# Values four units later in a dilated attention over past keys, with the maximum over partitions one tile later in its queue

## The chip, the cores and the metric

The kernel runs as one program on one core of a Trainium2 chip. The metric is the time of one execution in microseconds (us). The engines are PE (TensorE; PEld is its weight load), DVE (VectorE), ACT (ScalarE), POOL (GpSimd) and SP (SyncE, which here only starts transfers). Transfers that SP starts and gathers that POOL starts run on the same 16 DMA engines.

## The reference, cut to what matters

The program is a two-layer decoder trunk for a prompt of 512 tokens and for 8 sample sequences with 8 new tokens each. The change touches one stage of the second layer: the sample sequences attend, with 16 heads of 64, over a window of past keys and values at three dilations, and the three results are mixed by their softmax denominators:

```python
def _dilated_gather(q, k_all, v_all, q_idx, d, span):
    idx = q_idx[:, None] - d * jnp.arange(span + 1)[None, :]
    ...
    m = jnp.max(s, axis=-1)
    pr = jnp.exp(s - m[..., None])
    den = jnp.sum(pr, axis=-1)
    o = jnp.einsum('nqhk,nqkhd->nqhd', pr, vg.astype(f32)) / den[..., None]
    return m, den, o
...
stats = [_dilated_gather(q, k_all, v_all, q_idx, d, w // d) for w, d in DIL_PAIRS]
y = _mix_branches(stats)
```

DIL_PAIRS is (128,1), (512,4), (2048,16). The mix is the same as one softmax over all keys of the window, with the logarithm of how many of the three groups hold a key added to its score. The kernel does that, over the 1280 past keys of a sequence that belong to a group.

## The kernel before

**The stage.** `attend_past` does this stage, and, with other parameters, the paged attention of the first layer (the "FoX stage"). In the dilated call a sequence has nt = 10 tiles of 128 past keys (DILT) and all 8 sequences 80 (NT_). A K tile or a V tile holds 128 rows of 16 heads, 512 KB. A tile is two units (TU = 2) of 8 heads each, so a sequence has nu = 20 units and the stage N = 160. The first six tiles of a sequence are gathered rows (`gathered=6`): POOL starts an indirect DMA for each (L2583). The other four are plain loads that SP starts (L2586). KR = 4 buffers hold K tiles, VR = 8 hold V tiles, and no V tile is there when the stage begins (`V_home` is empty).

**The loop.** PE, ACT and DVE each run a loop over steps i. On PE, step i does `turn(i)` (four transposes of unit i, L1328), `products(i - 2)` (scores of unit i - 2 from halves KH and KL, L1339 to L1341), and, when i - VLAG is 3 modulo 4, `values` of the four units that end with i - VLAG (L1370). VLAG is nu + LEAD. With the last four units of a sequence go the new tokens' values (L1376) and the denominator (L1382). ACT copies the transposed unit to f16 (KH, L1410), DVE subtracts to get the rest (KL, L1430); three PSUM banks (NT) hold transposed units, so PE can be three units ahead of DVE. DVE also adds the bias to each four units of scores (`half`, L1439) and takes their maximum (L1444).

**Between a sequence's scores and its values** stands a chain over four engines. The last scores of sequence s are made in step 20s + 21. DVE then forms the maximum of each partition (cmx, L1455 and L1459); POOL takes the maximum over partitions (amx, `reduce_max`, L1276); DVE subtracts it from the scores in three parts (`less`, L1464); ACT exponentiates the parts (L1415); PE may then start `values` of sequence s (L1370), which before stands in step 20s + 23. DVE and ACT do `less` and the exponent inside their own loops, in steps 20s + 22 to 20s + 25, so what stands behind a `less` there waits with it.

**The queues.** POOL and SP each walk over t, from 4 to 89. At t each asks for K tile t, which waits until K tile t - 4 has been transposed (turn of unit 2t - 7), and for V tile t - BEHIND, which waits until V tile t - BEHIND - 8 is used; POOL does the gathered tiles and SP the plain ones. `reduce_max(s)` is in POOL's queue ahead of K tile 10s + 14. Before the walk POOL asks for V tiles 0 to 5 and SP for 6 and 7. BEHIND is 10. K tiles 0 to 3 are asked for earlier, during the prompt's attention. For the last sequence, V tiles 78 and 79 go into K buffers.

Of the kernel before, what the change touches and what calls it, by code (L numbers as in the profile page):

```python
# [28 lines left out]
DILT = 10  # L29
# [133 lines left out]
def build_trunk(nc, I, O):  # L163
# [31 lines left out]
    def sb(scope, name, shape, dt=F32):  # L195
        count[0] += 1
        return scope.enter_context(nc.sbuf_tensor(f"{name}_{count[0]}", shape, dt))
# [984 lines left out]
    def attend_past(nt, E, TU, KR, VR, LEAD, chunk0, Q, KNEW, VNEW, load_k, load_v, bias_of, new_bias_of, K_home, k_in, V_home=(), v_first=(), LANDED=16, V_LANDED=16, gathered=None):  # L1182
        QB, QH, QL = Q
# [13 lines left out]
        VLAG = nu + LEAD  # L1197
# [4 lines left out]
        with ExitStack() as sc:  # L1202
# [20 lines left out]
            def used_up_to(t):  # L1223
                return ((t + 1) * TU + SG - 1) // SG
# [3 lines left out]
            def is_direct(t):  # L1228
                return gathered is not None and t % nt >= gathered
# [7 lines left out]
            def k_landed(t):  # L1237
                if gathered is None:
                    return k_in[t % KR], LANDED * (t // KR + 1)
                return (k_direct if is_direct(t) else k_in)[t % KR], 16 * same_before(t, KR)  # L1240

            def v_home(t):


                x = t - LAST
                if VR <= x < VR + KR:
                    if gathered:
                        return K[x - VR], k_direct[x - VR], 16 * (sum(is_direct(u) for u in range(x - VR, NT_, KR)) + 1)
                    return K[x - VR], k_in[x - VR], LANDED * (NT_ // KR + 1)
                if gathered:  # L1250
                    return V[t % VR], (v_direct if is_direct(t) else v_in)[t % VR], 16 * same_before(t, VR)
                if x >= VR + KR:
                    t -= VR + KR
                    if x in late:
                        return V[t % VR], late[x], LANDED
                    return V[t % VR], v_in[t % VR], V_LANDED * (t // VR + 2)
                return V[t % VR], v_in[t % VR], V_LANDED * (t // VR + 1)

            def take_v(eng, t):
                x = t - LAST  # L1260
                if VR <= x < VR + KR:
                    eng.wait_ge(kt_ok, (NT_ - KR + x - VR + 1) * TU)
                elif x >= VR + KR:
                    eng.wait_ge(v_used, used_up_to(t - VR - KR))
                elif t >= VR:
                    eng.wait_ge(v_used, used_up_to(t - VR))
                dst, landed, _ = v_home(t)
                load_v(eng, t, dst, landed)

            def take_k(eng, t):  # L1270
                eng.wait_ge(kt_ok, (t - KR + 1) * TU)
                load_k(eng, t, K[t % KR], k_landed(t)[0])

            def reduce_max(pool, s):
                pool.wait_ge(cmx_ok, 2 * s + 2)
                nc.gpsimd.partition_all_reduce(amx[:, s % 2, :], cmx[:, s % 2, :], P, RMAX).then_inc(amx_ok, 1)  # L1276

            BEHIND = VR + KR - 2

            with nc.Block() as block:  # L1280
                @block.sync
                def _(sp):
                    if gathered:
                        for t in range(gathered, VR):
                            take_v(sp, t)
                        for t in range(KR, NT_ + BEHIND):
                            if t < NT_ and is_direct(t):
                                take_k(sp, t)
                            if t - BEHIND >= VR and is_direct(t - BEHIND):
                                take_v(sp, t - BEHIND)  # L1290
                        return
                    for t in range(KR, NT_):
                        take_k(sp, t)
                    for x in range(VR, nt):
                        if x < VR + KR or x in late:
                            take_v(sp, LAST + x)

                @block.gpsimd
                def _(pool):
                    if gathered:  # L1300
                        for t in range(min(VR, gathered)):
                            take_v(pool, t)
                        for t in range(KR, NT_ + BEHIND):
                            s, x = divmod(t - nt - KR, nt)
                            if x == 0 and s >= 0:
                                reduce_max(pool, s)
                            if t < NT_ and not is_direct(t):
                                take_k(pool, t)
                            if t - BEHIND >= VR and not is_direct(t - BEHIND):
                                take_v(pool, t - BEHIND)  # L1310
                        return
                    for t in range(NT_):
                        if t % nt == VR - 1:
                            reduce_max(pool, t // nt)
                        x = t - LAST
                        if t >= len(V_home) and (x < VR or (x >= VR + KR and x not in late)):
                            take_v(pool, t)
# [223 lines left out]
    def fox(decay):  # L1541
        with ExitStack() as outer:
# [161 lines left out]
            def bias_of(vs, t0, n):  # L1704
                v = decay[:, vs, :, t0:t0 + n].rearrange("p h t -> p t h")
                return v.unsqueeze(3).to_broadcast([P, n, 8, 8])
            attend_past(PAGES // 2, 1, 2, 4, 8, 2, 4, (QB, QH, QL), KNEW, VNEW, load_k, load_v, bias_of,
                        lambda s: nbias[:, s, :, :], K_home, k_in, V_home, v_first, LANDED=32)

# [852 lines left out]
    def dilated():  # L2562
        with ExitStack() as outer:
            odd_consts = sb(outer, "odd_consts", [P, width(at_od)])
            R = {k: odd_consts[:, o:o + n] for k, (o, n) in at_od.items()}
            QB, QH, QL = [sb(outer, n, [P, 2 * NSEQ, 4, 16], dt) for n, dt in (("QBd", F32), ("QHd", F16), ("QLd", F16))]
            KNEW = sb(outer, "KNEWd", [P, 8, NDEC])
            VNEW = sb(outer, "VNEWd", [P, D])
# [6 lines left out]
            def load_tile(name):  # L2575

                rows = I[name][0].rearrange("b w h d -> (b w) (h d)")

                def load(eng, n, dst, done):
                    seq, tile = divmod(n, DILT)  # L2580
                    if tile < 6:
                        at = bass.IndirectOffsetOnAxis(ap=old_rows[:, 6 * seq + tile:6 * seq + tile + 1], axis=0)
                        nc.gpsimd.indirect_dma_start(dst[:, :], None, rows, at, bounds_check=NSEQ * WIN - 1, oob_is_err=False).then_inc(done, 16)  # L2583
                    else:
                        first = seq * WIN + 1536 + (tile - 6) * P
                        eng.dma_start(dst[:, :], rows[first:first + P, :]).then_inc(done, 16)  # L2586
                return load
            load_k, load_v = load_tile("state_dil_k"), load_tile("state_dil_v")
# [7 lines left out]
            with ExitStack() as sc:  # L2596
# [72 lines left out]
                def stores(sp, a_out, d_out):  # L2669
# [13 lines left out]
                PT = [spare[:, 0:26 * P].rearrange("p (h t q) -> p h t q", h=2, t=13), sb(sc, "PTd", [P, 2, 13, P])]  # L2683
                attend_prompt(8, qkT[:, 0:8, :], qkT[:, 8:16, :], vrows, 0, lambda h, n: R["lc_prompt"][:, NPR - n:NPR], sc, S, PT, out_room=all_stored, on_sp=all_stored, on_pool=first_reads)

            attend_past(DILT, 2, 2, 4, 8, 0, 0, (QB, QH, QL), KNEW, VNEW, load_k, load_v,
                        lambda s, t0, n: R["lc_past"].rearrange("p (t q) -> p t q", t=DILT)[:, t0:t0 + n, :].unsqueeze(2).to_broadcast([P, n, 16, 8]),
                        lambda s: R["lc_new"][0:NDEC, 8 * s:8 * s + 8].unsqueeze(1).to_broadcast([NDEC, 16, 8]), K_home, k_in, gathered=6)

# [44 lines left out]
    with top:  # L2734
        with ExitStack() as even:
            decay = sb(even, "decay", [P, NSEQ, 8, PAGES])
            recycling(load_and_turn)(decay)
            recycling(fox)(decay)
        recycling(rwkv)()
        recycling(mlp)(UP0, DOWN0, 1)  # L2740
        recycling(dilated)()
        recycling(project_mixed)(ODOUT, 2)
        recycling(mlp)(UP1, DOWN1, 3)
        recycling(add_and_store)()
# [34 lines left out]
```

## Time and profile before

| what | us |
|---|---|
| median of three runs | 2640.57 (2637.73 to 2644.23) |
| the profiled execution | 2637.62 |
| its span in the trace | 2635.8 |
| the stage, first transpose to the step behind it | 1821.3 to 2133.7 |

The profiled execution is 2.95 us under the median. The span is from the first to the last instruction. In the views a time is the start in us from the beginning of the span, followed by the duration; "[3.44 <-ACT ST L1415]" says that the engine had been idle for 3.44 us and that ACT's instruction of line 1415, which writes ST, ended that. "issue" stands for a wait that no event in the trace explains. In a table by stretches PEclk is TensorE's granted clock as a share of 2.4 GHz (0.50 is 1.2 GHz), and DMA share the busy share of the 16 DMA engines.

### The profile page before, as it was taken

The page shows a single profiled execution, that of the slowest core. Times are in us where ns is not written, and L with a number is a line of the kernel's source. Part 1 is how long each engine was busy: PE and PEld are TensorE (multiplying, and loading weights), DVE is VectorE, ACT ScalarE, POOL GpSimd, SP SyncE. Part 2 cuts the span into 40 slices and gives each one's busy share as a digit, 9 for nine tenths or more (in the row PEclk, how much of TensorE's full clock was granted, in tenths as well). Part 3 has the DMA queues.
Part 4 walks back from the last instruction along what each step waited for, and adds up shares of the span by engine and source line. Part 5 has one row for each costly group of instructions (what it writes and reads, how often), then busy time and mean ns, then how long its engine had stood idle before and what let it go on. Part 6 is the DMA issues. An engine that isn't in the chain of part 4 may idle for free. (4 is left out here: it accounts for less than half of the span.)

```text
span 2635.8 us, 63510 instructions
## 1 busy us (share of the span) xinstructions
PE 2271.2 (86%) x26373; PEld 1753.4 (67%) x26373; DVE 1434.1 (54%) x2318; ACT 868.3 (33%) x1577; POOL 401.3 (15%) x452
## 2 busy tenths in 40 slices
PE   6788888887977997799999979998878776999998
PEld 3565777776746873567777757655666654777776
DVE  2436777775565546655422265566656657453323
ACT  2335444442241222343322131155333323333222
POOL 2003233332000000111100000034233310111000
PEclk8899989998977997899999989999788888999999
DMA  7423899997350025223323224443778731332331
GB/s 242 116 77 120 293 350 350 374 344 259 89 193 18 4 68 160 64 65 88 88 85 88 86 81 137 143 144 113 239 262 301 289 97 35 94 88 80 89 89 60
DMA packets 306665, 392.65 MB, mean 149 GB/s; under 512 B 23680, under 2 KB 224714, under 8 KB 306404
## 3 DMA queue, kind: packets, MB, share of 16 engines
q1 hardware_dynamic: 273988, 272.74, 32.5%
q0 software_dynamic: 32416, 116.15, 12.4%
q8 instruction: 198, 3.24, 0.5%
q14 instruction: 63, 0.52, 0.1%
HBM read 378.13 MB, written 10.70 MB: 148 GB/s over the span
## 5 line engine op out<-in xcount | busy, mean ns | idle before, releaser
L837 PE MATMUL bank<-yT,WH 128*128 128x288 f16 x3200 | 533.1, 290 | 45.9 <-DVE yT L691 34.6
L837 PEld LDWEIGHTS bank<-yT,WH 128*128 128x128 f16 x3200 | 314.5, 99 | 144.6 <-issue 48.4
L901 DVE SCALAR_TENSOR_TENSOR WL<-wring,WH 128x1024 f16<-128x1024 f32 x194 | 255.7, 1322 | 257.6 <-ACT WH L881 257.5
L1430 DVE TENSOR_TENSOR KL<-bank,KH 128x512 f16<-128x512 f32 x416 | 275.8, 686 | 187.7 <-ACT KH L1410 147.0
L1410 ACT CAST KH<-bank 128x512 f16<-128x512 f32 x416 | 238.4, 585 | 369.2 <-PE bank L1328 347.8
L837 PE MATMUL bank<-uT,WH 128*128 128x288 f16 x2048 | 338.2, 288 | 10.6 <-DVE WL L901 10.6
L837 PE MATMUL bank<-yT,WL 128*128 128x288 f16 x1600 | 331.5, 289 | 0.0
L881 ACT ACTIVATE WH<-wring 128x1024 f16<-128x1024 f32 x194 | 203.5, 1054 | 267.4 <-PE bank L837 221.4
L837 PEld LDWEIGHTS bank<-uT,WH 128*128 128x128 f16 x2048 | 201.7, 99 | 63.3 <-DVE WL L901 11.3
L837 PE MATMUL bank<-uT,WL 128*128 128x288 f16 x1024 | 210.8, 288 | 0.0
L837 PE MATMUL bank<-hT,WH 128*128 128x288 f16 x960 | 163.1, 294 | 29.4 <-DVE hT L728 18.8
L837 PEld LDWEIGHTS bank<-yT,WL 128*128 128x128 f16 x1600 | 158.5, 99 | 42.0
L1370 PE MATMUL bank<-vslot,ST 128*16 128x128 f32 x2720 | 116.5, 307 | 38.6 <-ACT ST L1415 25.4
L1339 PE MATMUL bank<-QH,KH 128*128 128x16 f16 x1024 | 106.8, 172 | 37.9 <-DVE KL L1430 25.2
L837 PEld LDWEIGHTS bank<-hT,WH 128*128 128x128 f16 x960 | 95.8, 100 | 57.0 <-DVE WL L901 30.5
L1328 PE MATMUL bank<-cst,vTd 128*128 128x128 f32 x640 | 121.5, 320 | 6.4 <-PEq L1045 2.0
L1339 PEld LDWEIGHTS bank<-QH,KH 128*128 128x128 f16 x1024 | 88.7, 98 | 52.4 <-DVE KL L1430 33.5
L1572 POOL DMA_INDIRECT vslot<-in_cache_fox_v,vrow_of x91 | 94.2, 1036 | 163.4 <-PE bank L1370 141.9
L837 PEld LDWEIGHTS bank<-uT,WL 128*128 128x128 f16 x1024 | 100.9, 99 | 26.1
L955 POOL TENSOR_TENSOR uT<-qa,uT 128x288 f32 x64 | 54.5, 852 | 406.3 <-ACT uT L949 406.3
L1370 PEld LDWEIGHTS bank<-vslot,ST 128*16 128x16 f32 x2720 | 77.0, 107 | 56.1 <-ACT ST L1415 26.1
L958 DVE TENSOR_SCALAR rd<-bank 128x288 f32<-128x288 f32 x64 | 29.3, 458 | 148.1 <-PE bank L837 148.1
(459 smaller groups left out, 4024.8 us busy)
## 6 DMA issues: line engine op xcount, KB each, us to landing
wring<-in_ada_w SPq DMA_DIRECT2D x96, 512.0 KB, 4.8
yT<-in_cache_fox_k SPq DMA_DIRECT2D x128, 256.0 KB
krows<-in_cache_fox_k SPq DMA_DIRECT2D x128, 256.0 KB
wring<-in_mlp_up SPq DMA_DIRECT2D x64, 512.0 KB, 4.1
wring<-in_mlp_down SPq DMA_DIRECT2D x64, 512.0 KB, 4.0
vTd<-in_state_dil_k SPq DMA_DIRECT2D x32, 512.0 KB
vslot<-in_state_dil_v SPq DMA_DIRECT2D x30, 512.0 KB
wring<-in_ev_w_in SPq DMA_DIRECT2D x26, 512.0 KB, 3.8
```

What stands on the lines that cost most here:

```text
L837: last = nc.tensor.matmul(bank[b + h][:, 0:HALF], w[s % 2][:, c, :], x[:, s % parts * KC + c, h * HALF:(h + 1) * HALF], start=(s % parts = ...
L881: nc.scalar.mul(WH[s % 2][:, :, :], w[:, :, :], WSCALE).then_inc(high_ok, 1)
L901: nc.vector.scalar_tensor_tensor(WL[s % 2][:, :, :], w[:, :, :], WSCALE, WH[s % 2][:, :, :], ALU.mult, ALU.subtract).then_inc(w_free, 1)
L955: nc.gpsimd.tensor_tensor(chunk_at(rest, oc, 0, HALF), qa[:, :], chunk_at(high, oc, 0, HALF), ALU.subtract).then_inc(rest_a, 1)
L958: nc.vector.tensor_scalar(rd[:, :], ps[:, 0:HALF], 0.0, 0.5 / WSCALE, ALU.max, ALU.mult).then_inc(relu_d, 1)
L1328: last = nc.tensor.transpose(b[:, j * P:(j + 1) * P], K[t % KR][:, 512 * part + j * P:512 * part + (j + 1) * P], ident)
L1339: nc.tensor.matmul(o, KH[i][:, jc], QH[:, v, j, :], start=True, stop=False)
L1370: last = nc.tensor.matmul(o[32 * j:32 * j + 16, 256 * e:256 * e + P], st[:, u, 16 * j:16 * j + 16], rows[:, 512 * part + j * P:512 * part ...
L1410: nc.scalar.copy(KH[i][:, :], turned[n % NT][:, :]).then_inc(hi_out, 1)
L1430: nc.vector.tensor_tensor(KL[i][:, :], turned[n % NT][:, :], KH[i][:, :], ALU.subtract).then_inc(lo_out, 1)
L1572: nc.gpsimd.indirect_dma_start(dst[:, :], None, v_rows, bass.IndirectOffsetOnAxis(ap=vrow_of[:, n:n + 1], axis=0), bounds_check=320 * PAGE ...
```

## The change

LEAD goes from 0 to 4 in the dilated call, so VLAG goes from 20 to 24: `values` of a sequence begins in step 20s + 27 and the loops run to step 184 in place of 180. BEHIND gets another formula, (VLAG - 6) // 2 + 1, which is 10 as before. `reduce_max(s)` goes to t = 10s + 15, behind the asks for K tile 10s + 14 and V tile 10s + 4. The first eight V tiles are no longer asked for ahead of the walk but two at a time inside it: V 0 and 1 behind K 4, V 2 and 3 behind K 5, V 4 and 5 at t = 6 (POOL), V 6 and 7 behind K 7 (SP). The FoX call takes the other branch of the queues and keeps its LEAD of 2.

```diff
--- before.py
+++ after.py
@@ -1275,17 +1275,23 @@
                 pool.wait_ge(cmx_ok, 2 * s + 2)
                 nc.gpsimd.partition_all_reduce(amx[:, s % 2, :], cmx[:, s % 2, :], P, RMAX).then_inc(amx_ok, 1)
 
-            BEHIND = VR + KR - 2
+            BEHIND = (VLAG - 6) // 2 + 1
+
+            def first_v(t):
+
+                at = len(V_home) + 2 * (t - KR)
+                return range(at, min(at + 2, VR))
 
             with nc.Block() as block:
                 @block.sync
                 def _(sp):
                     if gathered:
-                        for t in range(gathered, VR):
-                            take_v(sp, t)
                         for t in range(KR, NT_ + BEHIND):
                             if t < NT_ and is_direct(t):
                                 take_k(sp, t)
+                            for v in first_v(t):
+                                if is_direct(v):
+                                    take_v(sp, v)
                             if t - BEHIND >= VR and is_direct(t - BEHIND):
                                 take_v(sp, t - BEHIND)
                         return
@@ -1298,14 +1304,15 @@
                 @block.gpsimd
                 def _(pool):
                     if gathered:
-                        for t in range(min(VR, gathered)):
-                            take_v(pool, t)
                         for t in range(KR, NT_ + BEHIND):
-                            s, x = divmod(t - nt - KR, nt)
+                            s, x = divmod(t - nt - 5, nt)
                             if x == 0 and s >= 0:
                                 reduce_max(pool, s)
                             if t < NT_ and not is_direct(t):
                                 take_k(pool, t)
+                            for v in first_v(t):
+                                if not is_direct(v):
+                                    take_v(pool, v)
                             if t - BEHIND >= VR and not is_direct(t - BEHIND):
                                 take_v(pool, t - BEHIND)
                         return
@@ -2683,7 +2690,7 @@
                 PT = [spare[:, 0:26 * P].rearrange("p (h t q) -> p h t q", h=2, t=13), sb(sc, "PTd", [P, 2, 13, P])]
                 attend_prompt(8, qkT[:, 0:8, :], qkT[:, 8:16, :], vrows, 0, lambda h, n: R["lc_prompt"][:, NPR - n:NPR], sc, S, PT, out_room=all_stored, on_sp=all_stored, on_pool=first_reads)
 
-            attend_past(DILT, 2, 2, 4, 8, 0, 0, (QB, QH, QL), KNEW, VNEW, load_k, load_v,
+            attend_past(DILT, 2, 2, 4, 8, 4, 0, (QB, QH, QL), KNEW, VNEW, load_k, load_v,
                         lambda s, t0, n: R["lc_past"].rearrange("p (t q) -> p t q", t=DILT)[:, t0:t0 + n, :].unsqueeze(2).to_broadcast([P, n, 16, 8]),
                         lambda s: R["lc_new"][0:NDEC, 8 * s:8 * s + 8].unsqueeze(1).to_broadcast([NDEC, 16, 8]), K_home, k_in, gathered=6)
```

## Rows read from the trace of the kernel before

**Rows 1.** Busy time by stretch: a middle sequence and the last.
```profile
core 0: us, PE busy (x) PEld busy (x) DVE busy (x) ACT busy (x) POOL busy (x), PEclk, DMA share, GB/s
...
1969.00:2006.30 37.30, 29.55 (x528) 24.23 (x528) 23.69 (x43) 13.08 (x23) 13.09 (x13) 0.86 0.79 283
...
2080.80:2113.90 33.10, 25.07 (x488) 21.35 (x488) 22.49 (x40) 10.64 (x19) 9.11 (x9) 0.83 0.76 282
```

**Rows 2.** Waits of PE in 1821 to 2126 us: total, times, longest.
```profile
PE bank L1370 <- ACT ST L1415: 25.4, 8, 3.8
PE bank L1370 <- issue: 9.8, 28, 1.0
PE bank L1339 <- DVE KL L1430: 8.8, 11, 1.3
```

**Rows 3.** Timeline of all engines at one maximum over partitions, start us first.
```profile
2006.34 0.71 POOL L1276 PARTITION_ALL_REDUCE amx<-cmx  x1 [6.84 <-DVE cmx L1459]
...
2007.20 1.46 POOL L2583 DMA_INDIRECT vTd<-in_state_dil_k,old_rows  x1 [0.16 <-issue]
...
2007.80 0.63 ACT L1415 ACTIVATE ST<-ST 128x512 f32<-128x512 f32 x1 [2.42 <-DVE ST L1464]
...
2008.48 0.84 PE L1370 MATMUL bank<-vslot,ST 128*16 128x128 f32 x12 [3.44 <-ACT ST L1415]
```

**Rows 4.** Busy time by stretches of 3 us round the wait before that.
```profile
1970.00:1973.00 3.00, 1.76 (x32) 1.17 (x32) 1.72 (x3) 0.63 (x1) 2.41 (x2) 0.50 0.27 34
1973.00:1976.00 3.00, 3.00 (x38) 2.80 (x35) 0.20 (x1) 0.81 (x2) 1.98 (x2) 0.50 0.92 310
...
1988.00:1991.00 3.00, 2.12 (x34) 1.05 (x34) 2.11 (x4) 0.59 (x1) 2.16 (x3) 1.00 1.03 376
...
2006.00:2009.00 3.00, 0.52 (x12) 0.43 (x16) 2.73 (x5) 0.63 (x1) 2.20 (x3) 0.72 0.00 0
```

**Rows 5.** Timeline of PE behind the same wait: transposes of a unit, values of four.
```profile
1975.61 1.09 PE L1328 MATMUL bank<-cst,vTd 128*128 128x128 f32 x4
...
1978.01 1.07 PE L1370 MATMUL bank<-vslot,ST 128*16 128x128 f32 x32
...
1980.64 0.64 PE L1328 MATMUL bank<-cst,vTd 128*128 128x128 f32 x4
...
1981.42 0.64 PE L1328 MATMUL bank<-cst,vTd 128*128 128x128 f32 x4
```

**Rows 6.** Waits of PE in the earlier FoX stage, 290 to 634 us.
```profile
PE bank L1339 <- DVE KL L1430: 23.6, 27, 1.8
PE bank L1339 <- issue: 9.5, 20, 1.1
...
PE bank L1370 <- ACT ST L1415: 3.3, 1, 3.3
```

**Rows 7.** Busy time of one FoX sequence.
```profile
388.00:436.00 48.00, 39.23 (x799) 34.46 (x800) 36.12 (x61) 20.62 (x36) 17.12 (x19) 0.93 0.96 350
```

**Rows 8.** Busy time in a stretch of the first steps.
```profile
1830.00:1833.00 3.00, 0.89 (x11) 0.45 (x11) 0.58 (x1) 0.00 (x0) 1.87 (x2) 0.50 1.03 407
```

**Rows 9.** Timeline of POOL: its first K ask in the stage, first and last maximum.
```profile
1829.88 0.99 POOL L2583 DMA_INDIRECT vTd<-in_state_dil_k,old_rows  x1 [0.30 <-issue]
...
1857.24 0.72 POOL L1276 PARTITION_ALL_REDUCE amx<-cmx  x1 [7.18 <-PE bank L1328]
...
2113.90 0.71 POOL L1276 PARTITION_ALL_REDUCE amx<-cmx  x1 [15.02 <-DVE cmx L1459]
```

**Rows 10.** Timeline of PE: the tile that POOL's first K ask brings.
```profile
1836.40 0.90 PE L1328 MATMUL bank<-cst,vTd 128*128 128x128 f32 x3 [0.92 <-DMA vTd<-in_state_dil_k,old_rows]
```

**Rows 11.** Timeline of PE: values of the last sequence.
```profile
2116.05 3.62 PE L1370 MATMUL bank<-vslot,ST 128*16 128x128 f32 x64 [3.74 <-ACT ST L1415]
2121.08 0.63 PE L1370 MATMUL bank<-vslot,ST 128*16 128x128 f32 x16 [1.41 <-DMA vslot<-in_state_dil_v,old_rows]
```


## The prediction

> **What bounds the kernel now.** I read the tables by stretches first: the change touches one stage of 312.4 us (1821.3 to 2133.7), so only that stage can move. In a middle sequence of 37.3 us no engine is full [rows 1]: PE is busy 29.55 us, DVE 23.69, POOL 13.09, and the DMA engines 0.79 of the time, 29.5 us. The granted clock is 0.86, so PE spends about a quarter of the sequence at 1.2 GHz. Then I read PE's waits over the stage [rows 2]. The largest by far is 25.4 us in eight waits: PE stands before the values (L1370) until ACT has exponentiated (L1415). There are eight sequences, so this is one wait each. The timeline of one such place [rows 3] shows the chain: POOL's maximum starts at 2006.34, ACT's exponent at 2007.80, and PE's values at 2008.48 after 3.44 us of nothing.
>
> The table in 3 us stretches [rows 4] shows two consequences. First, the DMA engines run dry: share 0.00 in 2006 to 2009, although they are at 1.03 in 1988 to 1991, because K tiles are asked for only when PE has transposed older ones, and POOL's ask for K tile 10s + 14 stands behind the maximum (it goes out at 2007.20 [rows 3], 0.15 us after the maximum ends). Second, behind the wait that ends at 1971, PE works 1970 to 1976 at 0.50, that is 1.2 GHz, 4.76 us of busy time [rows 4]. A unit's transposes then take 1.09 us, against 0.64 a little later [rows 5].
>
> **The values four units later.** The chain's last link before PE is the exponent in ACT's step 20s + 23; PE meets its result in step 23 before and in step 27 after. It needs 2008.48 - 2006.34 = 2.14 us from the maximum's start [rows 3], and four steps of PE are at least 4 x 0.8 us (two units' transposes start 0.78 us apart when nothing holds them [rows 5]) plus the postponed values of the sequence before, 1.07 us [rows 5], plus the new tokens' part. So this wait goes, for sequences 0 to 6. For sequence 7 see the tail. Of 25.4 us the last is 3.74 [rows 11], so 25.4 - 3.74 = 21.7 us go.
>
> The clock: if PE no longer stands still, the work behind the wait runs at 2.4 GHz. The ratio is 0.64/1.09 = 0.59 [rows 5], so 4.76 us [rows 4] become 2.8: 1.96 us a sequence, 7 x 1.96 = 13.7 us. The lower bound is zero, if other short waits keep the clock down.
>
> What is late next is DVE. The chain, three subtractions (`less`), the normalisation (now in the same steps) and the units' own subtractions crowd in steps 21 to 27, and PE can be only three units ahead. The nearest row is the FoX stage, the same function with LEAD 2 [rows 6]: its wait on the exponent occurs once (3.3 us, at its end), but PE waits 23.6 us for KL, 2.95 for each of eight sequences, against 8.8/8 = 1.1 in our stage now [rows 2]. So the knot may cost up to 1.85 us a sequence; nothing, if PE's own work covers it. Ours has twice the heads' new-token work on PE in those steps, so I take a third, 0.6: 7 x 0.6 = 4.2 us lost.
>
> The Trainium skill, page "TensorE: Matmul & The Clock Gate", section "A second HAM failure mode: psum-queue depth-cycling", speaks against the clock's return: short, frequent idling between groups that rotate through PSUM banks made the clock swing without any long wait. By it the 13.7 us would be 0. The FoX row has a clock of 0.93 with many short waits [rows 7], so here I side with the row.
>
> Work removed or added: none. PE, DVE and ACT execute the same instructions; the four more loop steps only reorder them. V buffers come free four units later. V tile v is asked for behind the turn of unit 2v + 13 and its buffer is used up in step 2v + 11 at the latest, earlier on the same engine, so no ask waits longer; the data is needed in step 2v + 27 rather than 2v + 23. BEHIND stays 10. Cost nothing; the cover is those two units, and if it went, K asks behind the V ask would wait too.
>
> **The maximum one tile later.** POOL asks for K 10s + 14 and V 10s + 4 before it waits for cmx. Their two gathers are about 1 us each [rows 9], and POOL now stands idle for 6.84 us ahead of the maximum [rows 3], so they fit there if the turn of unit 20s + 21 comes 2.6 us ahead of it; between the two stand the second unit's scores, the new tokens' scores and DVE's six instructions on them, so I take it that they fit. The gain is that the dry spell of the DMA [rows 4] is shortened; it is within the terms above, since PE hardly ever waited for K. Bounded from the other side: if POOL is late, each maximum is later by at most the two gathers, 2.6 us with gaps, which the 4 steps of cover still hide. I count nothing.
>
> **The first V tiles.** POOL's first K ask goes out at 1829.88, after six V gathers [rows 9]; its tile ends a wait of 0.92 us at 1836.40 [rows 10]. That wait goes. But in 1830 to 1833 PE is busy only 0.89 of 3 us with the DMA at 1.03 [rows 8], waiting for "issue", and POOL and SP still ask for nearly the same bytes in the first 12 us. Upper bound: eight steps from 1821.3 to 1836.4, 15.1 us, at 0.8 us plus a start of 1.5 would save 7; lower bound 0.9. I take 2, near the row of the K wait. The Trainium skill, page "DMA: Bandwidth & Descriptors", section "Issuing engines are not separate DMA queues", says that transfers from all issuers share the 16 engines; by it alone, reordering the asks gains 0 here.
>
> **The tail.** In step 163 PE now has the values that end sequence 6 while the last chain runs, so part of the 3.74 us goes; V tile 74 is asked for before the last maximum, which takes away some of the 1.41 us wait [rows 11]. Against that, V 76 to 79 are asked for only when those values are done. Bounds 0 and 3.74 + 1.41 = 5.2; I take the middle, 2.5.
>
> **Sum.** 21.7 + 13.7 - 4.2 + 2 + 2.5 = 35.7 us off the profiled 2637.62, so 2601.9; the median of runs lies 2.95 higher, which gives 2604.9, rounded 2605.
>
> **Rivals.** All are on the median's scale.
> - *Down to the DMA's pace.* The dry spell fills and the sequences run at the transfers' speed: 29.5 us of transfers at the FoX share of 0.96 [rows 7] is 30.7 us; the last sequence 0.76 x 33.1/0.96 = 26.2. The seven maxima to maxima take 2113.90 - 1857.24 = 256.7 us now [rows 9], then 6 x 30.7 + 26.2 = 210.4: 46.3 off, with start and tail 50.8, so 2590. For it: DVE needs 23.7 us and PE, at 2.4 GHz throughout, 29.55 x 0.86 = 25.4 [rows 1]; against it: the same DVE knot.
> - *Only the knot moves, the clock stays.* 21.7 - 7 x 1.85 + 0.9 + 0 = 9.6 off: 2631. For it, the KL waits of FoX and the skill's rule; against, FoX's clock.
> - *Slower: code arrives late.* With the DMA full throughout, PE waits for "issue". In 1988 to 1991, at a DMA share of 1.03, PE lost 0.88 of 3 us [rows 4]; over all 37.3 us that is 10.9 us a sequence. At present the largest group of such waits has 9.8 us in eight sequences, 1.2 each [rows 2], so up to 9.7 more, by seven 68: at most 2605 + 68 = 2673. It decides from 35.7/7 = 5.1 us a sequence upward. Against it: FoX at a share of 0.96 has 9.5 us in its largest such group over eight longer sequences [rows 6].
> - *The change does nothing,* because the wait reappears in front of step 27: 2641. Slack of over 2 us speaks against it.
>
> **How the numbers follow.** Forecast 0.58 (its own range 2596 to 2616), DMA's pace 0.20, knot without clock 0.12, nothing 0.05, late code 0.05. About 0.3%, 8 us, is what a measurement of this kernel tells from no change. Faster by more: 0.58 + 0.20 + 0.12 = 0.90; within: 0.05; slower: 0.05. The range runs from 2587, a little under the DMA's pace, to 2629, up to the edge of the knot case, and leaves some 0.2 out.
>
> **What would show it.** Right: the wait PE <- ACT ST in the stage falls from 25.4 to under 4 us; the stretch from maximum to maximum is 32 to 34 us; the clock in it is over 0.93; KL waits rise from 8.8 to between 9 and 22; the DMA share in it is near 0.9 and no 3 us stretch has 0.00; K tile 10s + 14 is asked for before the maximum. Wrong: a clock still at 0.86 (knot case), "issue" waits that double (late code), or waits for vTd from the DMA of over 10 us in the stage (DMA's pace).

## The result and the profile after

| what | before | after |
|---|---|---|
| median, us | 2642.40 (six runs, 2637.73 to 2646.18) | 2623.64 (six runs, 2618.47 to 2631.19) |
| profiled execution, us | 2637.62 | 2627.43 |
| ratio of the times | | 0.9931, 95% interval 0.9909 to 0.9952 |

The change saves 0.69% of 2642.4 us, which is 18.2 us (interval 13 to 24). The forecast was 35.7 us: the sign came as forecast, the size is half. In after.py the lines of the stage stand 7 higher: transposes are L1335, scores L1346 to L1348, values L1377, KL L1437, the gathers L2590; L1276 is the same.

The two profiled executions differ by only 10.2 us, because they reach the stage at different times: its first transpose stands at 1821.3 us before and at 1832.2 after, although nothing ahead of it was changed. Over the 16 profiles of this study, whose kernels all have the same code ahead of the stage, that moment lies anywhere from 1814.9 to 1838.0: in the four without LEAD 4 up to 1824.6, in the twelve with it from 1819.4 up. The mean is 1820.8 in the four and 1828.4 in the twelve, and the kernel after, run a second time (`again` below), reached the stage at 1834.8. What makes it differ I didn't find. Behind the stage all 16 profiles take 506 to 509 us. With both LEAD 4 and the moved maximum the whole times below fall by about as much as the stage or more, which speaks against a cost of the change ahead of it. I read the stage alone, in three parts: **A** from its first transpose to the first maximum over partitions, **B** from there to the last maximum, **C** from there to the end of the last transposes. Before, they take 35.9, 256.7 and 14.2 us; after, 37.9, 229.2 and 18.0. All the gain is in B, and some is given back at both ends.

The table by stretches of the kernel after has B as a whole, a middle sequence and the last (columns as in [rows 1]):

```profile
1870.08:2099.23 229.15, 193.12 (x3600) 161.46 (x3604) 162.74 (x288) 88.98 (x157) 84.69 (x85) 0.89 0.86 302
...
1969.70:2004.50 34.80, 28.73 (x529) 24.00 (x528) 23.61 (x42) 13.04 (x23) 12.65 (x14) 0.89 0.88 304
...
2071.50:2099.20 27.70, 23.93 (x525) 20.73 (x526) 22.32 (x40) 11.09 (x20) 8.07 (x8) 0.93 0.87 315
```

The same view of before gives for B:

```profile
1857.24:2113.90 256.66, 203.07 (x3656) 166.51 (x3656) 163.52 (x291) 89.43 (x157) 85.81 (x85) 0.85 0.77 275
```

Against [rows 1], the middle sequence takes 34.8 us in place of 37.3 and the last 27.7 in place of 33.1. The number to look at is PE's idle time in B, length less busy: 53.6 us before, 36.0 after. The DMA share went from 0.77 to 0.86.

PE's waits after, between 1870 and 2100 us (answering to [rows 2]), from the view of waits:

```profile
PE bank L1346 <- DVE KL L1437: 18.0, 17, 5.5
PE bank L1377 <- issue: 7.1, 24, 0.4
...
PE bank L1335 <- DMA vTd<-in_state_dil_k,old_rows: 0.5, 1, 0.5
```

The wait on the exponent (values, ACT ST) is no longer among them; in B it had 21.6 us. KL's has grown to 18.0, of which 5.5 is one wait at the first maximum (3.4 of it lie ahead of B). The table in 3 us stretches, one stretch for the least DMA share of any between 1872 and 2097, and one that holds the third maximum, at 1934.66 (answering to [rows 4]):

```profile
1878.00:1881.00 3.00, 3.00 (x77) 2.82 (x77) 2.26 (x4) 2.34 (x4) 0.00 (x0) 1.00 0.37 98
...
1932.42:1935.42 3.00, 3.00 (x48) 2.73 (x50) 2.48 (x8) 1.17 (x2) 1.97 (x3) 0.50 0.81 250
```

No stretch is dry any more (0.37 is the least; in stretches of the same length between 1860 and 2111, before has four of 0.00). But PE still works whole stretches at 0.50, that is at 1.2 GHz, with no long wait in front of them: the view of waits has for PE in the 13 us from 1920 to 1933 only

```profile
PE bank L1346 <- issue: 1.0, 2, 0.5
PE bank L1377 <- issue: 0.3, 1, 0.3
PE bank L1348 <- issue: 0.3, 1, 0.3
```

The timeline of POOL after, at the third maximum, s = 2 (answering to [rows 3]):

```profile
1931.71 0.99 POOL L2590 DMA_INDIRECT vTd<-in_state_dil_k,old_rows  x1 [2.20 <-PE bank L1335]
1933.00 0.99 POOL L2590 DMA_INDIRECT vslot<-in_state_dil_v,old_rows  x1 [0.30 <-issue]
1934.66 0.71 POOL L1276 PARTITION_ALL_REDUCE amx<-cmx  x1 [0.67 <-PE bank L1335]
```

K tile 10s + 14 and V tile 10s + 4 now go out ahead of the maximum of sequence s, as the diff says, and the maximum still starts 0.10 us after DVE's last instruction on cmx. That holds for all but the first.

### The profile page after: what moved, and what is told of

Its sections match the earlier page's. It is cut to its first block and busy times, and to the rows that moved or that the text cites. A ratio compares the mean times of both kernels' runs of the same rounds, so it can differ in the third digit from the quotient of the medians.

```text
span 2625.7 us, 63510 instructions
## 1 busy us (share of the span) xinstructions
PE 2274.1 (87%) x26373; PEld 1758.6 (67%) x26373; DVE 1435.2 (55%) x2318; ACT 867.6 (33%) x1577; POOL 400.1 (15%) x452
## 5 line engine op out<-in xcount | busy, mean ns | idle before, releaser
L837 PE MATMUL bank<-yT,WH 128*128 128x288 f16 x3200 | 533.8, 290 | 45.9 <-DVE yT L691 34.7
L1437 DVE TENSOR_TENSOR KL<-bank,KH 128x512 f16<-128x512 f32 x416 | 276.0, 687 | 159.2 <-ACT KH L1417 121.8
L1346 PE MATMUL bank<-QH,KH 128*128 128x16 f16 x1024 | 106.1, 172 | 32.2 <-DVE KL L1437 23.9
L1377 PE MATMUL bank<-vslot,ST 128*16 128x128 f32 x2720 | 118.3, 310 | 13.2 <-issue 7.1
L1335 PE MATMUL bank<-cst,vTd 128*128 128x128 f32 x640 | 117.0, 311 | 7.5 <-issue 4.0
L1346 PEld LDWEIGHTS bank<-QH,KH 128*128 128x128 f16 x1024 | 88.5, 98 | 45.2 <-DVE KL L1437 30.9
L1347 PE MATMUL bank<-QL,KH 128*128 128x16 f16 x1024 | 103.5, 170 | 2.8 <-issue 2.7
```

The costliest lines, as they stand in the source:

```text
L837: last = nc.tensor.matmul(bank[b + h][:, 0:HALF], w[s % 2][:, c, :], x[:, s % parts * KC + c, h * HALF:(h + 1) * HALF], start=(s % parts = ...
L1335: last = nc.tensor.transpose(b[:, j * P:(j + 1) * P], K[t % KR][:, 512 * part + j * P:512 * part + (j + 1) * P], ident)
L1346: nc.tensor.matmul(o, KH[i][:, jc], QH[:, v, j, :], start=True, stop=False)
L1347: nc.tensor.matmul(o, KH[i][:, jc], QL[:, v, j, :], start=False, stop=False)
L1377: last = nc.tensor.matmul(o[32 * j:32 * j + 16, 256 * e:256 * e + P], st[:, u, 16 * j:16 * j + 16], rows[:, 512 * part + j * P:512 * part ...
L1437: nc.vector.tensor_tensor(KL[i][:, :], turned[n % NT][:, :], KH[i][:, :], ALU.subtract).then_inc(lo_out, 1)
```

## The experiments

**How they are compared.** A ratio over the whole program is known to some 0.2 to 0.45% either way, 6 to 12 us, which can't part two terms of a few us. So each kernel is also read by parts, from one profile. One execution's PE busy time in B scatters by several us (197.0 to 203.1 for the same code below), so only means over several kernels are used for it. Waits are sums of the groups in B, in us; a wait that starts ahead of B is counted whole, which adds some 3 us to KL where the first maximum is late and not made early.

| kernel | A | B | C | PE idle in B | clock in B | DMA share in B | ST / KL / DMA K waits | ratio, 95% interval |
|---|---|---|---|---|---|---|---|---|
| before | 35.9 | 256.7 | 14.2 | 53.6 | 0.85 | 0.77 | 21.6 / 7.0 / 1.5 | 1 |
| control | 37.3 | 258.2 | 13.6 | 61.2 | 0.90 | 0.76 | 25.0 / 10.5 / 3.6 | one run |
| first_v_only | 36.0 | 257.0 | 15.7 | 56.1 | 0.86 | 0.76 | 24.9 / 7.1 / 2.3 | 0.9984 (0.9962 to 1.0007) |
| reduce_only | 38.6 | 250.5 | 12.8 | 52.3 | 0.86 | 0.82 | 27.1 / 7.0 / 1.5 | 0.9965 (0.9942 to 0.9987) |
| lead_only | 37.0 | 247.6 | 18.2 | 44.0 | 0.85 | 0.79 | 0 / 14.0 / 8.4 | 0.9989 (0.9960 to 1.0018) |
| early_reduce | 35.9 | 252.3 | 18.6 | 44.7 | 0.83 | 0.78 | 0 / 16.4 / 3.9 | 0.9988 (0.9962 to 1.0015) |
| after | 37.9 | 229.2 | 18.0 | 36.0 | 0.89 | 0.86 | 0 / 18.0 / 0.5 | 0.9931 (0.9909 to 0.9952) |
| again | 38.7 | 237.0 | 18.4 | 39.8 | 0.87 | 0.86 | 0 / 20.3 / 0 | 0.9909 (0.9875 to 0.9943) |
| lead_reduce | 38.6 | 226.4 | 17.7 | 33.1 | 0.88 | 0.86 | 0 / 18.2 / 0 | 0.9905 (0.9880 to 0.9929) |
| primed | 33.7 | 236.5 | 17.8 | 38.1 | 0.88 | 0.86 | 0 / 15.4 / 0 | 0.9899 (0.9866 to 0.9932) |
| tail | 38.9 | 235.8 | 12.2 | 37.3 | 0.87 | 0.86 | 0 / 18.2 / 0 | 0.9924 (0.9883 to 0.9965) |
| primed_tail | 34.7 | 235.5 | 13.0 | 35.0 | 0.87 | 0.88 | 0 / 13.7 / 0 | 0.9873 (0.9835 to 0.9912) |
| no_v_primed_tail | 33.8 | 231.4 | 11.9 | 37.3 | 0.90 | 0.89 | 0 / 15.9 / 0 | 0.9872 (0.9827 to 0.9917) |
| two_later | 34.4 | 246.8 | 10.2 | 43.0 | 0.87 | 0.86 | 0 / 19.6 / 0 | 0.9888 (0.9866 to 0.9909) |
| half_direct | 38.7 | 228.8 | 14.7 | 36.1 | 0.87 | 0.75 | 0 / 17.2 / 0 | one run |
| half_v | 38.6 | 241.4 | 16.9 | 40.0 | 0.85 | 0.84 | 0 / 16.9 / 3.0 | one run |

### Which edit does it

`lead_only` is the kernel before with LEAD 4 alone, `reduce_only` with the maximum moved alone, `first_v_only` with the first V tiles moved alone:

```diff
-            attend_past(DILT, 2, 2, 4, 8, 0, 0, (QB, QH, QL), ...
+            attend_past(DILT, 2, 2, 4, 8, 4, 0, (QB, QH, QL), ...
```
```diff
-                            s, x = divmod(t - nt - KR, nt)
+                            s, x = divmod(t - nt - 5, nt)
```

> Edit one of three alone: the values four units later (LEAD 4); maximum and first V asks stand where they stood before. Three stretches of the stage are read: A, first transpose to first maximum (35.9 us before, 37.9 in the changed kernel); B, first to last maximum (256.7 and 229.2); C, last maximum to the last transposes' end (14.2 and 18.0). My theory: B is nearly all LEAD's, so B is 229 to 235; A stays 35 to 37 with the first maximum about 1.8 us behind its input as before; C is 17 to 20, because V 74 to 79 are asked for together at the end. Ratio to before 0.991 to 0.995. Rival, that the moved maximum (K tile 14 asked for earlier) makes half of B: B is 240 to 247, ratio over 0.996.

> Edit two of three alone: the maximum one tile later in POOL's queue, LEAD 0. My theory: the first maximum carries a change of POOL's configuration of 6.5 to 6.9 us that starts when the queue reaches it; one ask later it starts some 3 us later, so the first maximum is 4 to 6 us behind its input (1.8 before) and A is 38 to 40; B is within 3 us of 256.7, since the wait before the values is still there; C 13 to 15. Ratio 0.999 to 1.003. Rival, that the earlier ask for K tile 14 is worth something by itself: B is 246 to 252, ratio below 0.998.

> Edit three of three alone: the first eight V tiles two at a time between K tiles, LEAD 0, maximum as before. My theory: A falls by 0 to 3 us from 35.9 and B and C stay within 3 us; ratio 0.998 to 1.001. Rival, that this edit is what made A longer in the changed kernel: A is 38 to 41.

The theory for first_v_only held in the main, that for reduce_only had A right (38.6) and B wrong (250.5, in its rival's range), and that for lead_only failed: B is 247.6, just over its rival's range. Neither LEAD alone nor the first V tiles alone can be told from no change; the maximum alone gives 0.35%. In lead_only the ST wait is gone, yet B falls by only 9.7 us against the mean of the three kernels without either edit (257.3). The view of waits in its B says where the rest went:

```profile
PE bank L1339 <- DVE KL L1430: 14.0, 17, 4.0
...
PE bank L1328 <- DMA vTd<-in_state_dil_k,old_rows: 8.4, 5, 3.2
```

and the timeline of POOL says why K tiles come late:

```profile
1978.30 0.71 POOL L1276 PARTITION_ALL_REDUCE amx<-cmx  x1 [5.66 <-DVE cmx L1459]
1979.16 1.46 POOL L2583 DMA_INDIRECT vTd<-in_state_dil_k,old_rows  x1 [0.16 <-issue]
```

POOL still waits 5.66 us for the scores before it asks for K tile 10s + 14, as in [rows 3]. Before, PE stood still meanwhile; now it runs on and meets the tile that isn't there. reduce_only has the other half: its DMA share rises to 0.82, but PE waits as long as before for the exponent:

```profile
PE bank L1370 <- ACT ST L1415: 27.1, 7, 8.2
```

So `early_reduce` puts the maximum of the kernel after back to its old place, `lead_reduce` has LEAD and the maximum without the first V tiles, `again` is the kernel after a second time, and `control` the kernel before.

> The changed kernel with the maximum put back to where it stood before (ahead of the ask for K tile 10s+14). My theory: the configuration of POOL starts earlier, so the first maximum is 0 to 2.5 us behind its input in place of 5.0 and A is 33 to 35.5 in place of 37.9; B is 228 to 236; C 17 to 21. Ratio 0.990 to 0.994. Rival, that the first maximum is late for another reason (code or transfers): it is still 4 to 6 us late and A stays at 37 to 39.

> The changed kernel once more, nothing edited. My theory: the time before the stage scatters by some 10 us from execution to execution whatever the kernel, and the stage itself repeats: A 36 to 39, B 225 to 234, C 16 to 19; the stage's entry anywhere from 1812 to 1838 us; ratio 0.990 to 0.996. Rival, that the change made the stage's entry 10.9 us later: entry again at 1829 to 1836.

> Edits one and two together, without three: LEAD 4 and the maximum one tile later, the first V tiles asked for ahead of the walk as before. My theory after the runs so far: the two need each other (alone they took 9 and 6 us off B), and the first V asks do nothing for it: B is 229 to 239 as in the changed kernel, A 37 to 41, C 17 to 19; ratio 0.989 to 0.996. Rival, that it takes all three edits: B is 243 to 252.

> The kernel before once more, to see what repeats: A 35 to 37, B 253 to 260, C 13.5 to 16, entry 1812 to 1838 us.

The kernel with all but the moved maximum is again not to be told from before (0.9988): its theory, B of 228 to 236, failed (252.3), and its K waits are back. With LEAD and the maximum alone all of the gain is there (0.9905). From the views of early_reduce (waits) and lead_reduce (B):

```profile
PE bank L1335 <- DMA vTd<-in_state_dil_k,old_rows: 3.9, 2, 3.2
```
```profile
1860.22:2086.63 226.41, 193.35 (x3636) 162.57 (x3636) 162.72 (x288) 88.82 (x157) 85.53 (x86) 0.88 0.86 306
```

`again` repeats the kernel after, with a B of 237.0, a little over what was expected; B of one profile scatters. Over the six kernels that differ from the one after only at the ends of the stage or in the first V tiles (after, again, lead_reduce, primed, tail, primed_tail) B lies between 226.4 and 237.0, with a mean of 233.4 us, 23.9 below 257.3. LEAD alone gives 9.7 (5.0 in early_reduce, with the first V tiles), the maximum alone 6.8; together 23.9, more than the sum, though what stands for each edit alone is one profile. B of the kernel with the first V tiles alone is 257.0: that edit has no part in it.

### The start and the tail of the stage

In the kernel after, DVE's last instruction on the first cmx ends at 1865.10, and POOL's maximum starts 4.98 us later. In all seven kernels that have the maximum moved and nothing else done about it this is 4.8 to 5.6 us; in the five with the old place it is 1.8 to 3.5, so the first maximum was late before too. The timeline of POOL, and that of DVE with what waits for it:

```profile
1862.27 0.99 POOL L2590 DMA_INDIRECT vTd<-in_state_dil_k,old_rows  x1 [0.71 <-issue]
1870.08 0.72 POOL L1276 PARTITION_ALL_REDUCE amx<-cmx  x1 [6.82 <-issue]
```
```profile
1864.81 0.29 DVE L1466 TENSOR_TENSOR cmx<-cmx,ST 128x128 f32<-128x128 f32 x1
...
1870.84 0.69 DVE L1471 TENSOR_TENSOR ST<-ST,amx 128x512 f32<-128x512 f32 x1 [5.13 <-POOL amx L1276]
```

The trace has two records in POOL's queue that no view lists (start and duration in us, name, line):

```
before  1850.32 0.03 MODIFY_POOL_CONFIG L1276    1850.35 0.03 MODIFY_POOL_CONFIG L1276
after   1863.51 0.03 MODIFY_POOL_CONFIG L1276    1863.55 0.03 MODIFY_POOL_CONFIG L1276
```

The maximum comes 6.9 us behind them before [rows 9] and 6.5 after; the other seven maxima have no such records. Over the twelve kernels in which this maximum is the first, the time from the second record to it is 6.4 to 7.7 us. The records stand right behind the last ask ahead of the maximum, so with one more ask ahead of it (K tile 14; V tile 4 was asked for earlier) these microseconds begin later and end further past the moment at which cmx is ready. The Trainium skill, page "GPSIMD Engine Reference", section "2.1 Instruction dispatch", says that the first call of a freshly loaded kernel pays about 6 us behind MODIFY_POOL_CONFIG, with no instruction in the profile to show it; the 6.4 to 7.7 us here are near that.

At the tail, PE's timeline after shows that the wait of 3.74 us on the exponent [rows 11] fell to 0.72, and a wait for a V tile took its place:

```profile
2101.38 4.47 PE L1377 MATMUL bank<-vslot,ST 128*16 128x128 f32 x80 [0.72 <-ACT ST L1422]
2109.70 2.70 PE L1377 MATMUL bank<-vslot,ST 128*16 128x128 f32 x48 [3.84 <-DMA vslot<-in_state_dil_v,old_rows]
```

That tile, V 75, is asked for on POOL right behind the last maximum, while SP asks for V 76 to 79:

```profile
2100.10 1.46 POOL L2590 DMA_INDIRECT vslot<-in_state_dil_v,old_rows  x1 [0.16 <-issue]
```

`primed` has POOL take a maximum of a constant, which nothing uses, seven steps of the walk earlier (t = 8 in place of 15); `tail` asks for V 75 before the last maximum and for V 78 and 79 before V 76 and 77; `primed_tail` does both, and `no_v_primed_tail` does both without the edit of the first V tiles:

```diff
+                            if t == 8:
+                                nc.gpsimd.partition_all_reduce(amx[:, 1, :], C["ones"], P, RMAX)
```
```diff
-                        for t in range(KR, NT_ + BEHIND):
+                        for t in [*range(KR, NT_ + 6), NT_ + 8, NT_ + 9, NT_ + 6, NT_ + 7]:
...
-                            if x == 0 and s >= 0:
+                            if x == 0 and 0 <= s < NSEQ - 1:
...
+                            if t == NT_ + 5:
+                                reduce_max(pool, NSEQ - 1)
```

> The changed kernel with one extra maximum over partitions of a constant tile on POOL at t = 8, where POOL's queue stands idle, so that POOL's configuration for it is there before the first real one. Its result isn't used. My theory: the first maximum follows its input by 0.1 to 1 us in place of 5.0; A is 31.5 to 35 in place of 37.9; B and C as in the changed kernel; ratio 0.988 to 0.993. Rival, that the first maximum is late because its instructions or its inputs come late: it is still 3 us late or more and A stays at 36 to 39.

> The changed kernel with another order of the last asks: POOL asks for V tile 75 ahead of the last maximum, SP for V tiles 78 and 79 (whose buffers are free earlier) ahead of 76 and 77. My theory: C is 12.5 to 15.5 in place of 18.0, since the wait of 3.8 us for a V tile came from five tiles asked for within 3 us; A and B as in the changed kernel. Rival, that the values themselves or the clock make C: C stays at 17 to 19.

> Both of the two edits before on the changed kernel. If both theories hold, A is 31.5 to 35, B 225 to 234, C 12.5 to 15.5, the stage 270 to 283 (306.7 in the kernel before, 285.0 in the changed one), ratio 0.985 to 0.991. If neither does, the stage is 280 to 290.

> The kernel before with edits one and two, the early configuration and the new tail order, and without edit three (first V tiles asked for ahead of the walk). My theory: A 33 to 36, B 226 to 237, C 12 to 14, stage 271 to 286, ratio 0.984 to 0.989; edit three has no part in the gain. Rival, that edit three is worth something: B is 238 or more, or A over 37.

POOL's timeline in primed:

```profile
1848.98 0.99 POOL L2592 DMA_INDIRECT vslot<-in_state_dil_v,old_rows  x1 [0.30 <-issue]
1859.73 0.72 POOL L1309 PARTITION_ALL_REDUCE amx<-cst  x1 [9.76 <-PE bank L1337]
...
1871.64 0.71 POOL L1276 PARTITION_ALL_REDUCE amx<-cmx  x1 [1.95 <-DVE cmx L1468]
```

The two records now stand at 1850.21 and 1850.24, 9.5 us ahead of the maximum of the constant (7.5 to 9.5 us in the four kernels that have it; why it is longer I didn't find), and the first maximum that counts starts 0.11 us after its input. A falls to 33.7, 34.7 and 33.8 in primed, primed_tail and no_v_primed_tail, from a mean of 38.5 in the four with LEAD 4 and the moved maximum and without it (after, again, lead_reduce, tail): 4.4 us. In tail, PE's values of the last sequence run without a wait in the middle:

```profile
2102.72 5.71 PE L1379 MATMUL bank<-vslot,ST 128*16 128x128 f32 x128 [1.27 <-ACT ST L1424]
2108.26 1.04 PE L1379 MATMUL bank<-vTd,ST 128*16 128x128 f32 x32
```

and C is 12.2, 13.0 and 11.9 in tail, primed_tail and no_v_primed_tail, against a mean of 18.0 in the four with LEAD and the moved maximum (after, again, lead_reduce, primed): 5.6 us. The four expectations came in the main; C in tail fell a little further than expected. By the totals, primed_tail and no_v_primed_tail are the fastest kernels here, at 0.9873 and 0.9872; their intervals overlap those of the kernel after, so that they are faster than it rests on A and C.

### What holds the sequences at 33 us

`two_later` moves the maximum of primed_tail one K tile further (`t - nt - 6`). `half_v` moves half of each V tile from the ninth on, and `half_direct` half of each K and V tile that SP asks for.

> The version with the early configuration and the new tail order, and the maximum yet one tile later, behind the ask for K tile 10s+15 as well (the last one stays behind V 75). My theory: K tile 15 is asked for some 3 us earlier, but it waits for the turn of unit 20s+23, about when the maximum's input is ready, so the maximum slips by 1 to 3 us, which the four steps cover: B is 228 to 236, ratio 0.985 to 0.990. Rival, that the slip shows on PE: waits for KL rise by over 7 us and B is 238 to 250.

> The changed kernel with V tiles from the ninth on brought for 64 of 128 partitions only, so a quarter of the stage's bytes is left out and the values come from stale rows; every wait and every instruction of the engines stays. My theory: what still holds the sequences at 32 to 35 us is the transfers' saturation (PE's waits for issue, then 1.2 GHz), so B falls from 229 to 237 to 205 to 222 and the clock in B rises over 0.92. Rival, that DVE's knot and the chain hold them: B stays at 228 to 237.

> The changed kernel with the plain K and V tiles from the ninth on brought for half their columns (all 128 partitions), so a fifth of the stage's bytes is left out; scores and values use stale columns; all waits and instructions stay. My theory: what still holds a sequence at 32 to 35 us is short waits of PE for issue while the transfers are full, and the 1.2 GHz that follow, so the DMA share in B falls to 0.72 to 0.80, waits for issue from 20 to under 14 us, and B from 229 to 237 to 210 to 225. Rival, that these waits have nothing to do with the transfers: issue waits stay at 19 to 23 us and B at 229 to 238.

In two_later the second to the seventh maximum start 3.1 to 3.9 us after their input, because K tile 10s + 15 waits for its turn ahead of them. DVE's waits in the stage show it (in the kernel after this group has 6.9 us, 5.1 of them at the first maximum):

```profile
DVE ST L1475 <- POOL amx L1276: 22.6, 8, 3.7
```

B is 246.8, as its rival had it: 11.3 above primed_tail and 10 above the longest of the six. KL waits rise from 13.7 to 19.6, most of the 8.0 us by which PE's idle time in B grows; so the cover of four units no longer hides the slip. That one tile later is better than two rests on B of one profile: the ratios, 0.9888 and 0.9873, can't be told apart.

half_v leaves out nearly half of the V bytes, a quarter of all that the stage loads, but the share hardly falls (0.84), and B, 241.4, fits neither its theory nor its rival; it tells nothing. half_direct did lower it, to 0.75:

```profile
1874.74:2103.53 228.79, 192.66 (x3600) 162.18 (x3604) 162.46 (x288) 88.99 (x157) 85.52 (x86) 0.87 0.75 242
```

B is 228.8, as in the kernel after (229.2), and the "issue" waits in it come to 20.1 us, against 19.9. The rival had it so. My theory that the DMA's load makes PE wait for "issue" and holds the sequences at 32 to 35 us finds no support: with an eighth less of the DMA's time used, neither moves, in one run.

## Why the prediction was right in sign and twice too large

The parts add up: B gives 23.9 us; A gives back 2.1 (38.5 against 36.4 in the three kernels with LEAD 0 and the maximum in its old place), C 3.5 (18.0 against 14.5). 23.9 - 2.1 - 3.5 = 18.3, and 18.2 was measured. By the steps of the prediction:

- **The wait for the exponent goes: right.** It falls to 0 in B in every kernel with LEAD 4, and to 0.7 us in the stage of the kernel after. PE's idle time in B falls from a mean of 57.0 to 36.6, by 20.4 us, where 21.7 - 4.2 = 17.5 was forecast. Counting of each wait only what lies inside B, that is 23.2 us of the wait on the exponent, 2.4 of waits for K and 1.5 of "issue" less, and 6.7 of KL more.
- **The clock comes back: the term of 13.7 us failed, and it is the largest error.** PE's busy time in B falls from a mean of 200.3 us to 196.8, by 3.5, which is within its scatter; the mean clock goes from 0.87 to 0.88. By the trace's records of the granted clock, PE's busy time at 1.2 GHz in B is 57.6 us on the mean of the three kernels without either edit (66.0 in the profile of the forecast, 47.8 in control, the same code) and 55.9 on that of the six: the stretches behind the long waits are gone, and others took their place. So the term also stood on one profile with a low clock. The condition that the prediction named for a gain of almost nothing, that other short waits keep the clock down, fits what the runs show: with the long wait gone, KL waits (in after, 16 of 0.8 us on the mean beside the one of 5.5) and "issue" waits remain, and so do stretches at 0.50. No run took the short waits away, so that they are the cause is argued and not shown. The Trainium skill, page "TensorE: Matmul & The Clock Gate", section "A second HAM failure mode: psum-queue depth-cycling", against which the prediction sided with the FoX row [rows 7], tells of a clock that swings under short idling between groups that rotate through PSUM banks; the 0.88 here agrees with it, though no run ties it to the banks. Why FoX holds 0.93 with similar waits stays open.
- **The knot on DVE: mechanism right, size low.** KL waits inside B went from 8.2 us (mean of three) to 14.9 (mean of the six), 6.7 more where 4.2 was taken; the bound was 7 x 1.85 = 13. The 17.3 that the table gives for the six counts whole the wait at the first maximum:

```profile
1872.19 0.19 PE L1346 MATMUL bank<-QHd,KH 128*128 128x16 f16 x1 [5.48 <-DVE KL L1437]
```
- **"The maximum one tile later ... I count nothing": the step failed.** The gathers do fit, and the maxima are on time from the second on. But the edit isn't optional: without it (early_reduce) B is 252.3, with it 233.4 on the mean, and of these 18.9 us 8.1 are idle time (44.7 to 36.6) and 10.8 busy time at a lower clock (207.6 to 196.8, one profile against six). In lead_only the same comparison gives 14.2, 7.4 of it idle and 6.8 busy time. Of the idle time the waits for K tiles are 3.9 us in early_reduce and 8.4 in lead_only. The busy time goes with the clock: PE's busy time at 1.2 GHz in B is 79.8 and 69.9 us there. In lead_only the clock falls right behind each of the three longest K waits, but this makes only 10 of its 74 us at 1.2 GHz; that the K waits cause the rest is not shown. The first term took it for granted that the K tile of the next sequence would be there when PE no longer stops; that is this edit's doing. That PE "hardly ever waited for K" held only as long as it stood still for 3.4 us a sequence.
- **"If POOL is late, ... the 4 steps of cover still hide": wrong for the first maximum**, which is 5 us late (1.8 before), because its 6.5 us of configuration begin later. PE loses 5.5 us there in one KL wait.
- **The first V tiles: 2 us forecast, none found.** A is 36.0 with the edit alone against 35.9 and 37.3 without, and no_v_primed_tail has the same ratio as primed_tail.
- **The tail: 2.5 us forecast, 3.5 lost.** The wait of 3.74 us did shrink to 0.72, but what fills it is work on sequence 6 that used to lie in B, and the V tile that the prediction saw late ("against that ...") costs 3.84 us, more than the 1.41 it replaces [rows 11].

The shortfall in these terms: clock 13.7 - 3.5 = 10.2; start 2 + 2.1 = 4.1; tail 2.5 + 3.5 = 6.0; less 2.9 of idle time saved beyond the forecast: 17.4, against 35.7 - 18.3 = 17.4. Of the rivals, the knot without the clock has the right mechanism (its time, 2631, is 9.6 us off where 18.2 were measured, mostly since it took the knot at its upper bound of 13 where 6.7 were found). The runs speak against the DMA's pace, since half_direct with a lighter load is no faster (one run), and against late code, since "issue" waits in B didn't double (21.9 to 19.9 us). Of the signs, the ST wait, the KL waits, the DMA's share and the order of asks came as named; from maximum to maximum it takes 27.8 to 35.2 us, 32.7 on the mean; the clock, named with 0.93, is 0.89 in that profile.

Open: what the "issue" waits of 17 to 24 us in B are, which every kernel here has, what lowers the clock in stretches such as 1932 to 1935, and why the clock is lower yet with LEAD 4 and the maximum in its old place.

## What to carry to other kernels

When you remove a long wait, ask what else was hidden by the standstill: here a load that stood behind another wait in a queue, so that two edits took 24 us off the middle part together and 10 and 7 apart. Do not book a faster clock for a removed wait, and not from one profile: here the stretches at 1.2 GHz behind the long waits went and others came, and the same code showed 0.85 and 0.90. Check the first and the last round of a loop by themselves: a one-time set-up and the last loads turned the forecast gain at both ends into a loss, and an early call of the maximum and another order of the last asks took it back.

## What the runs showed of the hardware

The first maximum over partitions of the stage starts 6.4 to 7.7 us behind two short records that no view of the profile lists, and the early one of a constant 7.5 to 9.5 us. In the kernel after such pairs stand for the operations of L1179, L1276, L762, L1276 and L762, in this order: the maximum of the FoX stage had its own, and after another operation the pair comes again. POOL shows as waiting for "issue", or for whatever it waited for last (9.76 us, "PE bank", in primed). Bringing 64 of 128 partitions of the V tiles lowered what was moved (292 to 302 GB/s in the kernel after's two profiles, 214 here) and left the DMA engines' share at 0.84 (0.86 in those two).
